# Products of probabilities and latent keys: one fp32 product against three products of rounded high and low parts

**Profiler page.** One profiled execution on the slowest core, in us unless ns is written; L12 is line 12 of the kernel. 1 busy time (PEld: TensorE's weight loads), 2 busy tenths in 40 slices (PEclk: granted clock), 3 DMA queues, 4 the chain that ended last, 5 costly groups with the idle time before them and its releaser, 6 DMA issues.

```text
span 436.1 us, 5524 instructions; the slowest of 8 cores (431.1 to 436.1 us)
## 1 busy us (share of the span) xinstructions
PE 347.2 (80%) x2090; PEld 189.4 (43%) x2090; DVE 232.4 (53%) x522; ACT 126.9 (29%) x327; POOL 83.2 (19%) x89
## 2 busy tenths in 40 slices
PE   1899999999999999999856571927776767677764
PEld 1677676776455485765533321313222222222221
DVE  2656164232768881122467298997745354545453
ACT  4543263552659442101300331231211111111110
POOL 0296100000000000000037030531623232322000
PEclk9899999999999999999987575875955555555555
DMA  8999999585791997689419999999999999999993
GB/s 189 316 340 330 331 263 354 188 253 192 234 316 74 319 325 237 216 307 332 171 56 295 326 334 337 337 342 347 335 348 316 330 344 342 340 345 345 343 318 116
DMA packets 15535, 125.20 MB, mean 287 GB/s; under 512 B 1775, under 2 KB 2159, under 8 KB 3860
## 3 DMA queue, kind: packets, MB, share of 16 engines
q0 software_dynamic: 9504, 68.16, 46.5%
q1 hardware_dynamic: 5564, 55.40, 38.9%
q10 hardware_dynamic: 440, 1.27, 1.0%
HBM read 124.56 MB, written 0.27 MB: 286 GB/s over the span
## 4 chain that ended last, share of the span: by engine, by line
PE 52%; DMA 28%; DVE 9%; issue 6%; another core or an unknown queue 2%; ACT 1%; POOL 0%; SPq 0%; DVEq 0%; POOLq 0%; ACTq 0%
DMA stash<-in_experts,chosen 14%; PE wide_bank L457 13%; PE wide_bank L477 12%; DMA ring<-in_experts,chosen 11%; PE wide_bank L706 3%; DMA x_room<-in_xT 3%; PE wide_bank L854 3%; PE wide_bank L484 3%; PE wide_bank L492 2%; PE wide_bank L863 2%; PE wide_bank L532 2%; PE wide_bank L714 2%; DVE region_c L1493 1%; PE wide_bank L829 1%
## 5 line engine op out<-in xcount | busy, mean ns | idle before, releaser
L854 PE MATMUL wide_bank<-h_part,tail 64*128 64x512 f32 x256 | 67.6, 615 | 40.3 <-DVE region_b L1493 38.7
L854 PEld LDWEIGHTS wide_bank<-h_part,tail 64*128 64x128 f32 x256 | 29.4, 268 | 82.9 <-issue 77.9
L1147 ACT ACTIVATE region_b<-region_b 128x1 f32<-128x1 f32 x64 | 13.0, 203 | 143.9 <-DVE region_b L1493 141.7
L1493 DVE CUSTOM_DVE_ANT_0 region_c<-ring,wide_bank 128x1024 f32<-128x1024 f32 x30 | 36.6, 1220 | 30.5 <-DMA ring<-in_experts,chosen 28.6
L477 PE MATMUL wide_bank<-x_part,w_part 128*128 128x512 f32 x192 | 45.6, 394 | 0.0
L443 POOL DMA_INDIRECT squares<-in_experts,chosen x6 | 5.7, 954 | 197.7 <-DVE chosen L1456 176.3
L477 PEld LDWEIGHTS wide_bank<-x_part,w_part 128*128 128x128 f32 x192 | 35.5, 188 | 9.5 <-issue 1.5
L443 POOL DMA_INDIRECT ring<-in_experts,chosen x30 | 28.4, 948 | 46.5 <-PE wide_bank L863 43.4
L1159 DVE TENSOR_TENSOR w_part<-ring,w_part 128x1024 fp32r<-128x1024 f32 x10 | 12.9, 1293 | 36.6 <-ACT w_part L904 36.6
L863 PE MATMUL wide_bank<-ring,region_c 128*32 128x256 f32 x240 | 28.1, 555 | 0.0
L492 PE MATMUL wide_bank<-x_part,w_part 128*128 128x512 f32 x48 | 15.1, 483 | 11.0 <-ACT x_part L904 11.0
(11 more groups left out here) (285 smaller groups left out, 573.1 us busy)
## 6 DMA issues: line engine op xcount, KB each, us to landing
ring<-in_w SPq DMA_DIRECT2D x13, 2048.0 KB, 13.7
x_room<-in_w SPq DMA_DIRECT2D x3, 2048.0 KB, 14.6
late<-in_w SPq DMA_DIRECT2D x2, 2048.0 KB, 15.8
ring<-in_w SPq DMA_DIRECT2D x2, 1536.0 KB, 14.1
ring<-in_w SPq DMA_DIRECT2D x4, 512.0 KB, 11.4
ring<-in_xtok SPq DMA_DIRECT2D x1, 2048.0 KB, 9.8
region_a<-in_w SPq DMA_DIRECT2D x1, 2048.0 KB, 10.7
x_room<-in_xT SPq DMA_DIRECT2D x3, 512.0 KB, 12.5
```

What stands on the lines that cost most here:

```text
L854: last = mm(bank[2 * (i % 2) + g], selector[own, i % SELECTORS, :], h2_part[k][own, :], start=(k == 0), stop=(k == 1))
L1147: nc.scalar.activation(gelu[:, i:i + 1], dots[:, i:i + 1], ACT.Gelu).then_inc(gelued, 1)
L1493: v.tensor_tensor_reduce(product, expert_rows(i)[:, 0:D], wide_bank[i % 2][:], 1.0, 0.0, ALU.mult, ALU.add, dots[:, i:i + 1]).then_inc(dot ...
```

**Timings so far.**

- time, median of 3: 437.66 us
- the profiled execution's own time: 437.94 us
- its span, slowest core (all: 431.1 to 436.1): 436.1 us
- PE busy: 347.2 us, 80%
- PEld (weight loads, overlap PE) busy: 189.4 us, 43%
- VectorE (DVE) busy: 232.4 us, 53%
- ScalarE (ACT) busy: 126.9 us, 29%
- DMA: 125.20 MB, mean 287 GB/s
- chain that ended last: PE 52%, DMA 28%, DVE 9%, issue 6%

**Reference program.**

```python
ckv = rms_norm(c_kv, kv_latent_norm)            # 512 tokens x 256
kv  = einsum('bsr,rc->bsc', ckv, mla_w_ukv)     # 8 heads x (128 key + 128 value)
p   = softmax(q @ k.T * scale, causal)          # 8 heads
out = einsum('bhqk,bhkd->bhqd', p, v)
```

**Patch.** ScalarE's copies of the turned exponentials and of the latents now write tiles of type fp32r, which round. VectorE subtracts the rounded tile from the same bank and writes the low part. TensorE makes three products of 512 columns in place of each fp32 one, and waits for the low parts; the transpositions of pairs 2 and 3 also wait until the low part of the pair that used their bank is made. The tiles of the low parts lie over rooms that are free by then.

```diff
@@ TensorE, turning the exponentials
                 if a >= 2:
                     pe.wait_ge(turned_out, a - 1)
+                if a >= DA_TILES + 2:
+                    pe.wait_ge(prob_low, a - DA_TILES - 1)
@@ TensorE, the products
             pe.wait_ge(turned_out, TILES)
-            pe.wait_ge(ct_out, 2)
+            pe.wait_ge(prob_low, PAIRS)
+            pe.wait_ge(ct_low, 2)
             for r in range(RC):
                 for b in range(TB):
-                    last = mm(bank[4 + r], ckv_tok[:, b, r * P:(r + 1) * P], probT[:, b, :],
-                              start=(b == 0), stop=(b == TB - 1))
+                    for n, (k, m) in enumerate(PASSES):
+                        last = mm(bank[4 + r], ckv_tok[k][:, b, r * P:(r + 1) * P], prob[m][:, b, :],
+                                  start=(b == 0 and n == 0), stop=(b == TB - 1 and n == 2))
                 last.then_inc(r_mm, 1)
@@ ScalarE
-                copy(ckv_tok[:, 2 * k:2 * k + 2, :].rearrange("p b r -> p (b r)"), bank[4 + k]).then_inc(ct_out, 1)
+                copy(ckv_tok_hi[:, 2 * k:2 * k + 2, :].rearrange("p b r -> p (b r)"), bank[4 + k]).then_inc(ct_out, 1)
...
-                copy(probT[:, :, pair * P:(pair + 1) * P], bank[6 + a % 2].rearrange("p (b n) -> p b n", b=TB)
+                copy(prob_hi[:, :, pair * P:(pair + 1) * P], bank[6 + a % 2].rearrange("p (b n) -> p b n", b=TB)
@@ VectorE
             logits_of(DA_TILES + 3)
+            for k in range(2):
+                dve.wait_ge(ct_out, k + 1)
+                v.tensor_tensor(ckv_tok_lo[:, 2 * k:2 * k + 2, :].rearrange("p b r -> p (b r)"), bank[4 + k],
+                                ckv_tok_hi[:, 2 * k:2 * k + 2, :].rearrange("p b r -> p (b r)").bitcast(F32),
+                                ALU.subtract).then_inc(ct_low, 1)
+            for pair in range(PAIRS):
+                a, cols = DA_TILES + pair, slice(pair * P, (pair + 1) * P)
+                dve.wait_ge(turned_out, a + 1)
+                v.tensor_tensor(prob_lo[:, :, cols], bank[6 + a % 2].rearrange("p (b n) -> p b n", b=TB),
+                                prob_hi[:, :, cols].bitcast(F32), ALU.subtract).then_inc(prob_low, 1)
             dve.wait_ge(exped, TILES)
             chain(v.reciprocal(rtotal[:, DA_TILES:], total[:, DA_TILES:]))
```

More of the change, by code:

```diff
@@ L156, in program @@
         third_part = [alias.enter_context(nc.sbuf_tensor(f"third_part{k}", [P, D], F32R)) for k in range(2)]
+    with ExitStack() as alias:
+        prob_hi = alias.enter_context(nc.sbuf_tensor("prob_hi", [P, TB, T], F32R))
     region_b = sb("region_b", [P, 4096])
+    with ExitStack() as alias:
+        alias.enter_context(nc.sbuf_tensor("below_probs", [P, 4 * T], F32))
+        prob_lo = alias.enter_context(nc.sbuf_tensor("prob_lo", [P, TB, T], F32R))
     with ExitStack() as alias:
@@ L162, in program @@
     ka = region_b[:].rearrange("p (n t) -> p n t", t=T)
-    probT = region_b[:, 0:2048].rearrange("p (b n) -> p b n", b=TB)
     gT = region_b[:, 2048:4096].rearrange("p (c n) -> p c n", c=DC)
@@ L174, in program @@
     uv = squares[:].rearrange("p n t -> p (n t)").rearrange("p (c n) -> p c n", c=RC)
+    with ExitStack() as alias:
+        ckv_tok_lo = alias.enter_context(nc.sbuf_tensor("ckv_tok_lo", [P, TB, KV_RANK], F32R))
     stash = sb("stash", [P, 2 * D])
@@ L179, in program @@
     turns, kr = sb("turns", [P, T]), sb("kr", [P, T])
+    with ExitStack() as alias:
+        ckv_tok_hi = alias.enter_context(nc.sbuf_tensor("ckv_tok_hi", [P, TB, KV_RANK], F32R))
     bias = sb("bias", [P, DA_HEADS, T])
-    ckv_tok = bias[:, 0:2, :].rearrange("p a t -> p (a t)").rearrange("p (b r) -> p b r", b=TB)
+    ckv_tok, prob = (ckv_tok_hi, ckv_tok_lo), (prob_hi, prob_lo)
     rT = bias[:, 2:4, :]
@@ L275, in program @@
     gate_mm, gate_out = sem("gate_mm"), sem("gate_out")
-    ct_mm, ct_out, g_mm, g_out, r_mm, r_out = (sem(n) for n in ("ct_mm", "ct_out", "g_mm", "g_out", "r_mm", "r_out"))
+    ct_mm, ct_out, ct_low, g_mm, g_out, r_mm, r_out = (sem(n) for n in (
+        "ct_mm", "ct_out", "ct_low", "g_mm", "g_out", "r_mm", "r_out"))
+    prob_low = sem("prob_low")
     va_mm, va_sq, ya_done, yaT_mm, yaT_out = (sem(n) for n in (
```

**Forecast.** TensorE was taken to bound the kernel where the change acts: 5.67 us added less 6.87 removed gives -1.20, with VectorE's and ScalarE's work off the path. So 437.66 - 1.20 = 436.46, predicted as 436.4 us, range 435.3 to 437.7.

**Outcome.** New time over old: 0.9972, so close to no change.

| | before | after |
|---|---|---|
| time, median of 20 runs each | 437.75 us | 436.55 us |
| ratio to before, 95% interval | | 0.9972 (0.9960 to 0.9983) |
| the profiled execution's own time | 437.94 us | 438.37 us |
| span of its slowest core | 436.1 us (core 2) | 436.6 us (core 7) |
| mean of the eight spans | 434.2 us | 433.1 us |

The kernel is 1.20 us faster by the two medians, or 0.28% by the ratio, whose interval is 0.17% to 0.40% (0.7 to 1.8 us). The two profiled executions alone would say the opposite (438.37 against 437.94 us): core 7 of the later one started its products at 169.73 us, the other seven between 164.2 and 166.3 us. A change of 0.3% is read from the repeated runs and from stretches of the chain on one core, not from the spans of two executions.

The account below looks back on a forecast made before the run.

Parts of the forecast that it names:

- What bounds the stretch: From the last product of tokens through the latents-and-probabilities products to the value products, TensorE alone was said to bound, without a break.
- ruling the transfers out: Next weight loads are released by TensorE's progress; DMA queues carry only 0.20 from 175 to 180 us, so don't hold it up.
- The price of the rounded products: On TensorE, 24 rounded 128x512 products were to take 5.67 us in place of eight fp32 ones' 6.87: -1.20 us.
- VectorE's low parts are off the path: Six VectorE subtractions, 0.69 us each, were to end near 165.3, ahead of the products at 166.96, and not reach the path.
- The inversions behind them: VectorE's two gate inversions, 7.6 us with additions, were to end near 173, ahead of its next result wanted at 178.2.
- The way to the other side: Late VectorE subtractions hold bank-reusing transpositions: four waits of 0.69 us, 1.6 us slower, 439.2 us; chance 0.07 of slower by over 0.2%.
- Kept to the end: Downstream, weight transfers and first gather hang on TensorE's progress, so the whole 1.20 us was to last to the kernel's end.

**Why the prediction was right.**

Main cause: TensorE's products of latents and probabilities shrank from 6.87 to 5.56 us at a place where the chain of waits runs on TensorE alone, and that is the whole effect: 1.31 us in the trace, 1.20 us in the time (ratio 0.9972, 0.9960 to 0.9983). The forecast was 436.4 us, a gain of 1.20 us on 437.66; measured were 436.55 us against 437.75. That both gains read 1.20 us is in part luck: the interval of the measured one is 0.7 to 1.8 us, and the term from which the forecast was made was off by 0.11 us.

- **What bounds the stretch.** The prediction said TensorE, without a break. That held: the pieces before and behind the products kept their lengths of 3.46 and 3.60 us, and the start of the search for experts came 45.58 us after the first product in place of 46.89, on every core. With a single pass in place of three the products took 1.86 us, the search began 41.88 us after them, and the kernel took 434.06 us against 438.3 us of the kernel before. So time taken from TensorE here reaches the search one for one. The prediction's reason for ruling the transfers out was thin: it read a DMA share of 0.20 from 175 to 180 us, but from 180 to 212 us the trace before has 0.85 to 1.03. The single pass shows that they hold nothing up all the same: with a share of 0.98 from 170 to 180 us and 1.01 from 180 to 190 us (core 2), TensorE was busy without a gap.
- **The price of the rounded products.** The prediction took 24 products of the same shape from elsewhere in the trace, 5.67 us, and so -1.20 us. Measured were 5.56 us, and -1.31. The term was right to 0.11 us. Each rounded product takes 0.232 us, each fp32 one 0.859, so three passes cost 0.81 of one fp32 product. The Trainium skill, "FP8 and Floating Point Precision", section "TensorE Precision Notes", has true fp32 as four passes through the array, high and low parts of both sides. By that page three of the four would be 0.75 of 6.87 us, an estimate of 5.15 us; the direction agrees, and the measured 5.56 us decides.
- **VectorE's low parts are off the path.** The prediction gave each 0.69 us and put the last one's end 1.7 us before the products. Measured were 0.64 to 0.69 us and 1.5 us. With the low parts made and awaited but the products in fp32, the kernel took 438.22 us, 0.9998 of the kernel before (0.9989 to 1.0008), and the stretch from the products to the search kept its 46.89 us. The 4.0 us of added VectorE work cost nothing that could be measured.
- **The inversions behind them.** They were to end 5.2 us before VectorE's next result is wanted; VectorE stood idle 5.04 us there.
- **The way to the other side.** It was that the low part of pair 0 holds the transposition of pair 2. The prediction put it 0.56 us ahead of the transposition's weight load; it ended 0.57 us ahead. The price of this way, four waits of 0.69 us, was counted too high, as only the transpositions of pairs 2 and 3, and the products once, wait for low parts. With the gate inversions put ahead of the low parts this wait does come, 7.80 us long, and the kernel takes 446.87 us, 1.0198 of the kernel before. The waits that the change adds can be costly; the order on VectorE keeps them empty. What the prediction did not have in its sum for that case is the clock: the 3.90 us of work behind the wait took 5.50 us on the slowest core, at a mean granted clock of 0.74, and 6.19 us in the mean of the eight.
- **Kept to the end.** The prediction had weight loads and gathers move with TensorE. The first gather starts 10.4 us after the search both before and after (cores 0, 3 and 7), and from the search to the end a core took 221.5 us before and 221.6 us after. That the last tenths of a large saving come through is less sure: with the single pass the mean of the eight spans fell by 4.8 us where the chain up to the search had lost 5.0.

**What to carry to other kernels.**

An fp32 product of 512 columns that stands alone on the chain can be made as three rounded passes for about 0.8 of its time, if another engine has slack right there for the subtractions that make the low parts. Price the passes from a place of the same trace that already has them, and then compare, for each new wait, the end of the low part with the moment at which TensorE would come to it. Put long work of that engine behind the low parts: 8 us of inversions in the other order cost 9.9 us.

**What the runs showed of the hardware.**

- A wait of TensorE can cost more than its length. With the gate inversions ahead of the low parts TensorE stood 7.80 us without work, and the granted clock fell from 1.00 to 0.50 (1.2 GHz) while it stood. The next 3.90 us of work took between 5.50 us and 7.02 us, depending on the core, with the same wait on each; then the rows show 1.00 again. The Trainium skill, "TensorE: Matmul & The Clock Gate", Part 1, has the throttled state, half of 2.4 GHz, as the default that activity lifts. By that page the work after a long wait starts slow, and the trace agrees.
- The rounded passes at 512 columns came at 0.232 us each (5.56 us for 24, 1.86 us for 8), over a quarter of an fp32 product's 0.859 us (0.215). In the key products of the kernel before they came at 0.236 us. What the difference comes from wasn't tried.
- In the profiled execution before, cores 0 to 3 show ScalarE waiting 10.3 to 11.0 us, from about 230 us on, for what the trace calls another core or an unknown queue; after the change cores 4 to 7 show it (10.3 to 11.0 us). If the chain of waits is followed back from 260 us, this wait stands on it, and yet it isn't seen in the end: from the search to the end of the span the cores with it took 221.7 us before and 221.3 us after, those without 221.3 and 221.8 us. The DMA share behind it is 0.99 (250 to 425 us, core 2 of the kernel before), so a likely reason, not tested, is that the transfers set the end.
